# Token rows of an expert item: an indirect DMA and turns on TensorE in place of one-hot products

## The diff under test

The tokens are written once, as plain float32 rows, to a DRAM tensor `toks`. For each item a product of `sel` with pairs (gate, token number) gives the gate and the token of each slot (`find`, in two columns of the bank of the turned inner blocks); GpSimd then fetches the rows of these tokens with an indirect DMA (`fetch`), and `gather` turns the fetched rows, 8 transposes, ahead of block 9. Slots are picked two items ahead (`pick(i + 2)` in item i). `selt` is made on VectorE by comparing the token number of a slot with 0 to 255 (`place`), so `sel` isn't turned any more. The first item's rows still come from a product with `sel`, in float32 on the unsplit tokens. In the tail of an item the order changes: the turned rows are copied and split during blocks 10 and 11, the last turn stands inside block 10, VectorE splits block 11 after the inner product of the last group, and ScalarE splits block 12 in two halves.

```diff
@@ -192,15 +193,17 @@
         blo = sb("blo", [P, BSPLIT, BIG], F32R, over=split_room, skip=4 * BSPLIT * BIG)
         assert places["q"][0] + 4 * BRAW * BIG <= places["g"][0]
         braw = sb("braw", [P, BRAW, BIG], F32, over=across("q", 4 * BRAW * BIG))
-        hth = sb("hth", [P, TT, D], F32R, over="g")
-        htl = sb("htl", [P, TT, D], F32R, over="g", skip=4 * TT * D)
+        rows_out = sb("rows_out", [P, TT, D], F32, over="g")
+        rows_in = sb("rows_in", [P, D], F32, over="g", skip=4 * TT * D)
+        tokens_at = sb("tokens_at", [P, 1], mybir.dt.int32)
+        toks = nc.dram_tensor("toks", (T, D), F32, kind="Internal").ap()
         xgh = sb("xgh", [P, KC, P], F32R, over="mga")
         xgl = sb("xgl", [P, KC, P], F32R, over="mga", skip=4 * KC * P)
         ysh = sb("ysh", [P, D], F32R, over="cv")
         ysl = sb("ysl", [P, D], F32R, over="cv", skip=4 * D)
         act3 = sb("act3", [P, 3 * P], F32, over="up")
         inner = sb("inner", [P, 3 * P], F32, over="up", skip=12 * P)
-        sel = sb("sel", [P, TT, P], F32R, over="up", skip=24 * P)
+        sel = sb("sel", [P, TT, P], F32, over="up", skip=24 * P)
         selt = sb("selt", [P, T], F32R, over="up", skip=32 * P)
         ith = sb("ith", [P, 2, 3, P], F32R, over="up", skip=40 * P)
         assert base[0] <= nc.sbuf_usable_end, base[0]
@@ -214,11 +217,13 @@
         mean_of = con[:, C_SM:C_SM + 1].broadcast_to([P, P])
         expert_no = con[:, C_SM + 3:C_SM + 3 + NEXP]
         before = con[:, C_TRI:C_TRI + P]
-        slot_no = con[:, C_IOTA:C_IOTA + P]
-
-        slot_of = small[:, 128:128 + 2 * 12].rearrange("p (i t) -> p i t", t=TT)
-        gate_of = small[:, 152:152 + 2 * 12].rearrange("p (i t) -> p i t", t=TT)
+        slot_no, token_no = con[:, C_IOTA:C_IOTA + P], con[:, C_IOTA:C_PAIR]
+
+        slot_of = small[:, 128:128 + 2 * 13].rearrange("p (i t) -> p i t", t=TT)
+        pair_of = con[:, C_PAIR:C_COS].rearrange("p (i t k) -> p i t k", t=TT, k=2)
+        gate_of = pair_of[:, :, :, 0]
         slot_gate = small[:, 176:177]
+        slot_token, next_pair = small[:, 177:178], small[:, 178:180]
         plan = small[:, 180:184].bitcast(mybir.dt.int32)
         def vec(l, what, c):
@@ -376,6 +383,22 @@
             nc.gpsimd.memset(ysh[:, :].bitcast(F32), 0.0).then_inc(yh_done, 2)
             nc.gpsimd.memset(ysl[:, :].bitcast(F32), 0.0).then_inc(yl_done, 2)
             nc.gpsimd.memset(selt[:, :].bitcast(F32), 0.0).then_inc(st_done, 1)
+
+            def fetch(i):
+                pool.wait_ge(next_done, i + 1)
+                pool.wait_ge(gath_done, i)
+                pool.sem_inc(fetch_due, 1)
+                nc.gpsimd.indirect_dma_start(rows_in[:, :], None, toks[:, :],
+                                             bass.IndirectOffsetOnAxis(tokens_at[:, 0:1], 0)).then_inc(row_in, 16)
+
+            for b in range(4):
+                t, at = b % 2, slice((b // 2) * 512, (b // 2) * 512 + 512)
+                pool.wait_ge(row_done, b + 1)
+                nc.gpsimd.dma_start(toks[t * P:(t + 1) * P, at], rows_out[:, t, at]).then_inc(row_out, 16)
+            pool.wait_ge(row_out, 4 * 16)
+            n = n_items(pool)
+            with pool.Fori(0, n, 1) as i:
+                fetch(i + 1)
         @block.scalar
@@ -583,23 +606,27 @@
                     if d == F - 1:
                         split_hi(DOWN0 + d + 4)
-            def split_block(i, j):
+            def split_block(i, j, part=None):
                 act.wait_ge(blanded[j % BRAW], i * (16 * NB // BRAW) + 16 * (j // BRAW + 1))
                 act.wait_ge(unit_done, i * NB + (UNITS + j - BSPLIT + 1))
                 w = cols(j % NB)
-                nc.scalar.copy(bhi[:, j % BSPLIT, 0:w], braw[:, j % BRAW, 0:w]).then_inc(hi_done, 1)
+                at = slice(0, w) if part is None else slice(part * (w // 2), (part + 1) * (w // 2))
+                ins = nc.scalar.copy(bhi[:, j % BSPLIT, at], braw[:, j % BRAW, at])
+                if part != 0:
+                    ins.then_inc(hi_done, 1)
             def tokens():
                 for b in range(4):
                     act.wait_ge(tok_tr, b // 2 + 1)
-                    nc.scalar.copy(hth[:, b % 2, (b // 2) * 512:(b // 2) * 512 + 512], TOK[b][:, :]).then_inc(tokh_done, 1)
+                    nc.scalar.copy(rows_out[:, b % 2, (b // 2) * 512:(b // 2) * 512 + 512],
+                                   TOK[b][:, :]).then_inc(row_done, 1)
             def rows(i):
                 act.wait_ge(gath_done, i + 1)
-                nc.scalar.copy(slot_gate, pb[2][:, 0:1])
+                act.wait_ge(unit_done, i * NB + (UNITS - 2))
                 for b in range(2):
                     nc.scalar.copy(xgh[:, 4 * b:4 * b + 4, :], pb[b][:, :]).then_inc(xgh_done, 1)
@@ -638,15 +665,16 @@
                             w = GROUPS[gr]
                             act.wait_ge(trh_done, i * 4 + (gr + 1))
                             nc.scalar.copy(ith[:, gr % 2, 0:w, :], pb[3][:, 0:w * P]).then_inc(fh_done, 1)
-                        if j == NB - 1:
+                        if j == 9:
+                            rows(i + 1)
+                            split_block(i, 12, part=0)
+                        elif j == 10:
+                            split_block(i, 12, part=1)
+                            split_block(i, 13)
+                        elif j == 11:
                             outputs(i + 1)
                         else:
                             split_block(i, j + BSPLIT)
-                        if j == 10:
-                            rows(i + 1)
-                        if j == 1:
-                            act.wait_ge(str_done, i + 1)
-                            nc.scalar.copy(selt[:, :], pb[3][:, 0:T]).then_inc(st_done, 1)
             start()
             mixer(0)
@@ -973,13 +1001,6 @@
                 nc.vector.tensor_tensor(blo[:, j % BSPLIT, 0:w], braw[:, j % BRAW, 0:w],
                                         bhi[:, j % BSPLIT, 0:w].bitcast(F32), ALU.subtract).then_inc(lo_done, 1)
-            def tokens():
-                for b in range(4):
-                    dve.wait_ge(tokh_done, b + 1)
-                    at = slice((b // 2) * 512, (b // 2) * 512 + 512)
-                    nc.vector.tensor_tensor(htl[:, b % 2, at], TOK[b][:, :], hth[:, b % 2, at].bitcast(F32),
-                                            ALU.subtract).then_inc(tokl_done, 1)
-
             def route():
                 lg, mx, ix = small[:, 48:64], small[:, 84:100], small[:, 100:116].bitcast(U32)
@@ -1013,7 +1034,6 @@
                          t == TT - 1)
                 then(nc.vector.tensor_tensor(chose, one, two, ALU.add))
                 assert step[0] == CHOSE_AT
-                tokens()
                 dve.wait_ge(ex_done, 1)
                 e = small[:, 80:80 + TT]
                 then(nc.vector.tensor_scalar(small[:, 82:84], e, 1.0, None, ALU.add), True)
@@ -1066,8 +1086,26 @@
                         slot_of[:, bass.ds(i, 1), t:t + 1].rearrange("p i t -> p (i t)")
                     nc.vector.tensor_scalar(sel[:, t, :], slot_no, where, None, ALU.is_equal).then_inc(chosen, 1)
-            def rows(i):
-                for b in range(2):
+            def spots(i):
+
+                dve.wait_ge(found, i + 1)
+                dve.wait_ge(pair_done, i)
+                nc.vector.tensor_copy(tokens_at[:, :], pb[3][:, 509:510])
+                nc.vector.tensor_copy(next_pair, pb[3][:, 508:510]).then_inc(next_done, 1)
+
+            def take_pairs(i):
+                dve.wait_ge(next_done, i + 1)
+                dve.wait_ge(f32_done, i * 4 + FF)
+                dve.wait_ge(st_done, i + 1)
+                nc.vector.tensor_copy(small[:, 176:178], next_pair).then_inc(pair_done, 1)
+
+            def place(i):
+
+                dve.wait_ge(pair_done, i + 1)
+                nc.vector.tensor_scalar(selt[:, :], token_no, slot_token, None, ALU.is_equal).then_inc(st_done, 1)
+
+            def rows(i, *halves):
+                for b in halves:
                     dve.wait_ge(xgh_done, i * 2 + (b + 1))
                     nc.vector.tensor_tensor(xgl[:, 4 * b:4 * b + 4, :], pb[b][:, :].rearrange("p (c s) -> p c s", c=4),
                                             xgh[:, 4 * b:4 * b + 4, :].bitcast(F32), ALU.subtract).then_inc(xgl_done, 1)
@@ -1091,7 +1129,10 @@
             def moe():
                 split_block(0, 0)
                 route()
-                rows(0)
+                rows(0, 0, 1)
+                spots(0)
+                take_pairs(0)
+                pick(1)
                 for j in range(1, BSPLIT - 1):
                     split_block(0, j)
                 n = n_items(dve)
@@ -1103,10 +1144,18 @@
                             w = GROUPS[gr] * P
                             dve.wait_ge(unit_done, i * NB + (UNITS + j + 1))
                             dve.wait_ge(fs_done, i * 4 + (FF + gr + 1))
+                            if gr == 0:
```

(85 more changed lines are left out.)

## What the kernel has to compute

```python
def swiglu(h, w1, w3, w2):
    return (jax.nn.silu(h @ w1) * (h @ w3)) @ w2

def moe(h, router, w1, w3, w2):          # D_MODEL = 1024, EXPERT_D_FF = 1408
    logits = (h @ router).astype(jnp.float32)
    top_val, top_idx = lax.top_k(logits, TOP_K)
    top_w = jax.nn.softmax(top_val, axis=-1)
    gate = jnp.sum(jax.nn.one_hot(top_idx, N_EXPERTS, dtype=jnp.float32) * top_w[..., None], axis=-2)
    out = jnp.zeros_like(h)
    for e in range(N_EXPERTS):
        out = out + gate[..., e:e + 1] * swiglu(h, w1[e], w3[e], w2[e])
    return out
```

## Baseline

| | before |
|---|---|
| median of 3 runs | 1368.12 us |
| lowest, highest | 1366.96, 1369.43 us |
| profiled execution: time, span | 1368.85, 1367.0 us |
| busy, PE / weight loads / DVE / ACT / POOL | 1349.4 / 1304.9 / 1126.8 / 754.5 / 3.4 us |
| chain that ended last | PE 96%, DVE 2%, ACT 1%, DMA 1% |
| DMA | 295.67 MB, mean 216 GB/s |

### Its profile

How to read it: one execution, slowest core, us unless ns; L and a number is a source line. 1 busy time by engine, 2 the same in 40 slices (tenths; PEclk the granted TensorE clock), 3 DMA queues, 4 the chain that set the end, 5 groups by cost and what they waited for, 6 DMA issues and landing times.

```text
span 1367.0 us, 25320 instructions
## 1 busy us (share of the span) xinstructions
PE 1349.4 (99%) x9782; PEld 1304.9 (95%) x9782; DVE 1126.8 (82%) x1527; ACT 754.5 (55%) x837; POOL 3.4 (0%) x10
## 2 busy tenths in 40 slices
PE   8999999999999999999999999989999999999997
PEld 8998999999999999999899999989999999999996
DVE  5999988987676655599999898768888889789796
ACT  6534445565554444543444647446666666666664
POOL 0000000000000000000000000000000000000000
PEclk9999999999999999999999999989999999999998
DMA  7666444555465555466645455637888888888870
GB/s 257 201 189 192 159 141 150 177 169 182 155 205 182 184 185 185 141 198 188 199 139 152 150 177 181 218 141 263 347 317 315 331 322 330 315 338 332 336 277 31
DMA packets 57106, 295.67 MB, mean 216 GB/s; under 512 B 6336, under 2 KB 6464, under 8 KB 44608
## 3 DMA queue, kind: packets, MB, share of 16 engines
q1 hardware_dynamic: 57024, 294.51, 62.6%
HBM read 293.44 MB, written 1.05 MB: 215 GB/s over the span
## 4 chain that ended last, share of the span: by engine, by line
PE 96%; DVE 2%; ACT 1%; DMA 1%; issue 0%; SPq 0%; DVEq 0%; ACTq 0%
PE pa L1152 15%; PE pa L1156 15%; PE pa L1153 15%; PE pa L1475 9%; PE pa L1281 6%; PE pa L1457 6%; PE pa L1458 6%; PE pa L1461 6%; PE pb L1156 2%; PE pb L1153 2%; PE pb L1152 2%; PE pb L1432 1%; PE pb L1431 1%; PE pb L1304 1%; PE pb L1291 1%; PE pb L1503 1%
## 5 line engine op out<-in xcount | busy, mean ns | idle before, releaser
L390 ACT CAST whi<-raw 128x1024 fp32r<-128x1024 f32 x290 | 302.6, 1047 | 309.2 <-PE pa L1156 223.7
L669 DVE TENSOR_TENSOR wlo<-raw,whi 128x1024 fp32r<-128x1024 f32 x290 | 353.8, 1221 | 97.4 <-ACT whi L390 94.6
L973 DVE TENSOR_TENSOR blo<-braw,bhi 128x3072 fp32r<-128x3072 f32 (+1 forms) x98 | 301.3, 3093 | 38.4 <-ACT bhi L591 38.1
L591 ACT CAST bhi<-braw 128x3072 fp32r<-128x3072 f32 (+1 forms) x98 | 251.2, 2564 | 33.1 <-PE pa L1461 33.1
L681 DVE SCALAR_TENSOR_TENSOR cv<-up,con,cv 128x256 f32<-128x256 f32 x480 | 200.7, 478 | 0.0
L1152 PE MATMUL pa<-hnh,whi 128*128 128x256 f32 x768 | 189.9, 285 | 0.0
L1153 PE MATMUL pa<-hnl,whi 128*128 128x256 f32 x768 | 188.3, 283 | 0.0
L1457 PE MATMUL pa<-bhi,xgh 128*128 128x384 f32 (+1 forms) x512 | 163.6, 329 | 2.2 <-DVE xgl L1072 2.2
L1458 PE MATMUL pa<-bhi,xgl 128*128 128x384 f32 (+1 forms) x512 | 161.0, 324 | 0.0
L1153 PEld LDWEIGHTS pa<-hnl,whi 128*128 128x128 f32 x768 | 147.4, 192 | 0.0
L1152 PEld LDWEIGHTS pa<-hnh,whi 128*128 128x128 f32 x768 | 147.3, 192 | 0.0
(11 more groups left out here) (234 smaller groups left out, 2384.2 us busy)
## 6 DMA issues: line engine op xcount, KB each, us to landing
raw<-wts SPq DMA_DIRECT2D x290, 512.0 KB, 3.6
braw<-big SPq DMA_DIRECT2D x72, 1536.0 KB, 7.4
braw<-last_group SPq DMA_DIRECT2D x24, 1024.0 KB, 4.9
con<-consts SPq DMA_DIRECT2D x1, 1752.0 KB, 12.3
x<-xt SPq DMA_DIRECT2D x4, 256.0 KB, 6.2
out<-yout SPq DMA_DIRECT2D x4, 256.0 KB, 2.3
con<-consts SPq DMA_DIRECT2D x1, 137.5 KB, 2.5
```

The source lines that it names most:

```text
L390: nc.scalar.copy(whi[:, u % RING, :], raw[:, u % RING, :]).then_inc(hi_done, 1)
L591: nc.scalar.copy(bhi[:, j % BSPLIT, 0:w], braw[:, j % BRAW, 0:w]).then_inc(hi_done, 1)
L669: nc.vector.tensor_tensor(wlo[:, u % RING, :], raw[:, u % RING, :], whi[:, u % RING, :].bitcast(F32), ALU.subtract).then_inc(lo_done, 1)
L973: nc.vector.tensor_tensor(blo[:, j % BSPLIT, 0:w], braw[:, j % BRAW, 0:w], bhi[:, j % BSPLIT, 0:w].bitcast(F32), ALU.subtract).then_inc(lo ...
```

## On the chip

Faster: a run takes 1.5% less time than it did.

| | before | after |
|---|---|---|
| median | 1367.33 us (5 runs, 1366.96 to 1369.43) | 1346.86 us (5 runs, 1345.32 to 1348.26) |
| ratio, 95% interval | | 0.9847, 0.9834 to 0.9859 |
| profiled span | 1367.0 us | 1345.7 us |
| busy PE / DVE / ACT / POOL | 1349.4 / 1126.8 / 754.5 / 3.4 us | 1327.4 / 1127.8 / 749.8 / 13.3 us |

The kernel is 20.5 us faster; the point forecast was 1357 us. The busy time of TensorE falls by 22.0 us, that of VectorE not at all. One item after, in the view of the earlier trace rows: length, PE, PEld, DVE, ACT, POOL, granted clock, DMA share, GB/s.

The account below looks back on a forecast made before the run. TensorE was taken as the limit: 2.86 us less work per item, 22.9 us for eight, cut by stalls of about 0.7 and up to 1 us to 9 to 13 us. Forecast 1357 us, range 1346 to 1367.

Parts of the forecast that it names:

- The TensorE term: Expert loop, per item: 4.13 us of TensorE work goes, 0.88 and 0.39 us come, leaving 2.86 us less.
- The fetch is free: Expert loop: the fetch has most of an item to land and adds 0.5 MB to 17 MB.
- The stall ahead of the last down block: Tail of an item: TensorE waits about 0.7 us while VectorE still has inner product, split and other work.
- The stall in the next item: Start of next item: VectorE enters about 1.1 us later, has 0.7 us more work, 1.3 us slack; up to 1 us.
- The sum: Expert loop: after the stalls, 1.1 to 1.7 us of gain remain per item, 9 to 13 us in all.
- The first selection: Once, for the first item: selection in full fp32 on the tokens may cost 1 to 2 us.
- The rival: Expert loop: VectorE's order becomes the limit, 3 us or more stalls per item, or late fetch; about 1374 us; slower 0.09.

## Looking back

### Why the prediction had the direction and missed the size

**Main cause.** The change takes 4.13 us of one-hot products and turns of the selection off TensorE in every item and puts 1.22 us there (eight turns of the fetched token rows 0.88, the product that gives gate and token number 0.34), in a loop in which TensorE was busy for all of its 53.26 us. The item, one pass of the loop, fell to 50.70 us, 2.56 less, eight times: 20.5 us. That is the measured gain (1367.33 to 1346.86 us); outside the loop, 1.6 us less ahead of it and 1.0 us more behind it nearly cancel in the profiled spans. With the eight turns repeated until they took 3.50 us, and everything else of the change kept, the kernel took 1368.06 us, the time of before within 0.1%.

**The TensorE term: right.** The prediction said 2.86 us less TensorE work per item; the rows after give 4.13 - 1.22 = 2.91.

**The fetch is free: right.** It said that the indirect DMA has most of an item to land. It lands in 6.9 to 9.9 us, its rows are used about 27 us after its issue, and no engine waits. The DMA share of an item rose from 0.85 to 0.93, in a shorter item with 0.5 MB more. In the item the weight transfers of 1 MB now land in a median of 7.3 us and not 4.9, those of 1.5 MB in 8.5 and not 8.4, without anyone waiting for them. The Trainium skill, "Trainium Kernel Development and Optimization", Key Constraints, says that transfers issued from GpSimd and from SyncE run on the same 16 DMA engines and interleave; the trace agrees, as in the 9.7 us in which one fetch was under way (1036.0 to 1045.7) its packets took 14% of the time of the 16 engines and those of the weights 83%.

**The stall ahead of the last down block: wrong, 0.7 us forecast, none measured.** The prediction took the gather for the time in which VectorE caught up, and expected TensorE to wait once it was gone. It gives no account of the eight turns, 0.88 us, that stand ahead of block 9: that is time for VectorE just before the tail (blocks 10 and 11) begins. The inner product of the last group starts 0.29 us into the tail and even waits for TensorE; the low part is done 0.37 us before block 11 begins. With the turns ahead of block 7 the inner product started 0.89 us into the tail, block 11 waited 0.26 us and lost 0.25 more in its products, and 0.24 came back in the next item, so that the item took 50.94 us. Even without the time that the turns give, the stall was thus 0.26 us and not 0.7.

**The stall in the next item: wrong, up to 1 us forecast, 0.26 measured.** VectorE does enter the next item later against TensorE, as forecast: its split of block 13 (the second block of the next item) starts 2.28 us after that item's first up product (1022.71 to 1024.99), before 1.43 us (1029.60 to 1031.03), so 0.85 us later and not 1.1. And the steps added there cost 0.13 us (two copies, 1034.80 to 1034.93) and 0.26 us (placing, 1037.85 to 1038.11) by their pace, not the 0.7 us taken for them, and the prediction took up to 1 us where its own figures give 1.1 + 0.7 - 1.3 = 0.5. With the placing of the outputs' selection moved behind the first turned group the stall went to 0.07 us and the item to 50.46 us.

**The sum.** The forecast left 1.1 to 1.7 us of gain per item; 2.56 came. The step that failed is the price of VectorE's lateness: stalls of 1.2 to 1.8 us per item were taken off the gain, and 0.35 us was lost, 0.26 of it to a stall. That is 7 to 11 us over eight items, and covers the distance of 10 us from 1357 to 1346.86 us.

**The first selection: 1 to 2 us of cost forecast, 0.2 measured.** Its products took 4.11 us, and 3.88 before. What wasn't forecast is 1.0 us lost at the end of the kernel, where the output rows wait behind splits made for a next item.

**The rival.** The prediction's way to a slower kernel, VectorE's order as the limit with 3 us or more of stalls, is real for another order. With the fetch and the turns kept, and the order of the tail put back, the kernel took 1375.18 us, slower than before: TensorE stood 2.2 us per item for a low part that VectorE made behind the split of a later block, and ran the next block at a granted clock of 0.52, then 0.74. The order thus doesn't save time by itself, as the kernel with the repeated turns shows, but with the old order put back none of the saving was left.

### What to carry to other kernels

Where one engine is busy all through a loop, what is taken off it is worth its pace in the chain times the count, provided that the results needed next don't stand behind long work on a second engine; cutting 3 us between two blocks without moving that work cost more than it saved here. Lay out the second engine's timeline against the new length before putting a price on a stall: where the remaining small work stands (ahead of the tail or within it) decides whether it hides the second engine's lateness. Price short VectorE steps by the distance between starts, not by the shown length: here a copy shown as 0.15 us held the next step up by 0.07, a comparison shown as 0.34 us by 0.26.

### What the hardware showed

With the old order of the tail, a stop of 2.2 us of TensorE cost 1.8 us more after it ended: twelve products took 4.60 us and not 2.77. The granted clock was 1.00 up to the stop, 0.52 in the 2.3 us after it (the lower of the two levels, 1.2 of 2.4 GHz, for nearly all of that stretch), 0.74 in the next 2.3 us, and 1.00 again. The Trainium skill, "TensorE: Matmul & The Clock Gate", section "Part 1: The HAM clock gate", says that a gate passes half of the clock's pulses unless TensorE has been busy recently; this trace agrees, with 1.00 before the stop and 0.52 behind it.

The fall needn't come at once. In the changed kernel TensorE does the first selection and the pair product, stops for 1.85 us and begins the first up product of the first item at 919.88. The products then start 0.17 to 0.18 us apart at a granted clock of 1.00, and from 921.7 on 0.32 us apart:

```profile
921.30:926.00 4.70, 4.70 (x22) 4.70 (x20) 4.70 (x2) 1.68 (x2) 0.00 (x0) 0.64 0.28 71
```

Stops of 0.26 us, measured with the turns ahead of block 7, left the granted clock at 1.00. Behind them twelve products took 3.02 us in the chain against 2.77, so of the 1.8 us about 1.6 go with the lower clock.
